# Strassen's seven block products from the third chunk on instead of the fourth, in the gated stages of three chains

## The chip, the cores and the metric

The kernel runs on one core of one Trainium2 chip. Its engines are PE (TensorE, matrix products into PSUM), DVE (VectorE), ACT (ScalarE), POOL (GpSimd) and SP (SyncE, which here issues the DMAs). The metric is the device time of one execution in microseconds (us); lower is better.

## The reference

Three blocks of a network follow each other on an activation x of 512 tokens by 1024 features. The first is left alone by the change. The second has two layers, the third one. Each of these three layers ends with the same gated feed-forward part, with 2816 hidden features:

```python
h2 = rms_norm(x, g_ffn[layer])
gate = jnp.einsum('bsd,df->bsf', h2, w_gate[layer])
up = jnp.einsum('bsd,df->bsf', h2, w_up[layer])
x = x + jnp.einsum('bsf,fd->bsd', jax.nn.silu(gate) * up, w_down[layer])
```

In the third block gate and up come out of one matrix, and the rest is the same. All of it is float32.

## The kernel before

**Chains.** Each of the three layers ends in a stage that is called a chain here: an output projection (class Rows), the norm, the gated part (class Seven), and the down projection (Rows again). Each engine has its own list of instructions, written out by hand in the methods multiply (PE), round (ACT), rest (DVE) and load (SP). An engine works through its list in order; semaphores hold it back until what it needs is there.

**Float32 on PE.** Each operand is split into two parts, hi and lo. ACT makes hi by a copy that rounds (round, round_block, round_tokens), DVE makes lo by subtracting hi (rest, rest_block, rest_tokens), and PE multiplies three times, hi by hi, hi by lo, lo by hi. One such matmul is called a pass below.

**Chunks.** The 2816 hidden features are 11 chunks of 256. A plain chunk has its gate half and its up half, each with 2 tiles of 128 features by 8 blocks of 128 input features by 3 passes: 96 passes that stream 512 columns (lines 237 to 239). It goes to four PSUM banks, and behind it DVE scales the banks by the norm (line 795), ACT takes the SiLU (line 778) and DVE multiplies (line 805). The counter `made` counts the tiles so finished.

**Seven products.** The last chunks are done in Strassen's way: the input (1024 features by 512 tokens) and the weights of a chunk are cut into quarters, and seven products of sums of quarters give gate and up. One product has 2 tiles by 4 blocks by 3 passes, 24 passes of 256 columns (lines 1070 to 1072), so a chunk has 168. Products are numbered through, n = 7q + j: q is the chunk among those done so, j the place in it (FIRST_FIRST, FIRST_SUM, ALL_BUT_ONE, SECOND_FIRST, UP_SUM, LAST, ALL are 0 to 6).

**What the first product needs.** DVE first norms the input (normalize, 8 instructions, line 1105) and makes four sums of quarters (sum_tokens, lines 1116 to 1121). Seven token operands, four of them sums, are then split into hi and lo (round_tokens on ACT, line 1135; rest_tokens on DVE, line 1140). The weights need sums of their own (combine_first, combine_up, combine_three, lines 1145 to 1155), and each block is split (round_block line 1090, rest_block line 1100). In the chunk that is first, PE waits before every product for a count of split token operands, and before product 0 that is five of the seven:

```python
        if q == 0:
            pe.wait_ge(self.sum_split, {self.SECOND_FIRST: 6, self.ALL: 7}.get(j, 5))
```

The normed input is there only after the norm's root, which is known while PE works on chunk 0; the finish of chunk 0 (finish(0, 0)) stands ahead of normalize on DVE.

**Slots of the weights.** The hi and lo of the blocks have four slots, two of them left by the gate half of the ring and two by the up half. A block is split three products ahead (AHEAD = 3), but not before the product that had its slot is done:

```python
        if n >= end - 2:
            return 2 * self.up_slot + end - 1 - n
        return (2 * self.gate_slot + n) % 4
```

```python
            act.wait_ge(self.multiplied, self.slot_before(n) + 1)
```

`slot_before(n)` is the last product before n in the same slot, so mostly n - 4. The last two blocks take the slots of the up half, because the gate half goes to the down projection. With 8 chunks there are 56 products, and block 54 takes the slot that product 51 had. PE also waits, before the products 2, 4, 5 and 6 of a chunk, until ACT has copied earlier results out of the banks (keep, line 1170): before j = 4 for the copy of j = 2, before j = 5 for the copy of j = 1. In round, the copy of j = 2 stands behind round_block(n + 3) of the turn with j = 2, so at the end of a chain behind the split of block 54.

**Loads.** SP brings weights for the plain chunks in units of 1 MB and for the products in four blocks of 512 KB a chunk. The first four blocks wait until the last plain chunk's halves are split, because some lie where those were.

Of the kernel before, what the change touches and what calls it, by code (L numbers as in the profile page):

```python
# [36 lines left out]
class Core:  # L37
# [38 lines left out]
    def work(self, at, *dims):  # L76
        return self.cut(WORK_AT + at, *dims)
# [140 lines left out]
def walk(engine, n, visit, ahead=None, first=None):  # L218
    if ahead and first is None:
        ahead(0)  # L220
    first = first or 0
    bodies = max(n - first - 2, 0) // 2
    if bodies:
        with engine.Fori(0, bodies) as i:
            for j in range(2):
                if ahead:
                    ahead(2 * i + first + j + 1)
                visit(2 * i + first + j, (first + j) % 2)
    for c in range(first + 2 * bodies, n):
        if ahead:  # L230
            ahead(c + 1)
        visit(c, c % 2)
# [31 lines left out]
CT = CHUNK_COLS // P  # L264
# [439 lines left out]
class Gated:  # L704
    SEMS = ("scaled", "silus", "made", "biased", "convolved", "conv_steps")
    STARTS = {"made": CT + 1}
    PLAIN = FF_CHUNKS

    def __init__(self, ring, norm, gate_w, up_w, hidden, conv, sems):
        self.core, self.norm, self.weights, self.hidden = ring.core, norm, (gate_w, up_w), hidden  # L710
        self.taps, self.width, self.bias = conv if conv else (None, 0, None)
        self.conv = conv
        self.units = ring.take((self.PLAIN,) * 2, (CT * self.PLAIN,) * 2)
        self.scaled, self.silus, self.made, self.biased, self.convolved, self.conv_steps = sems
# [3 lines left out]
    def load(self, sp):  # L718

        def visit(c, j):  # L720
            for half, w in enumerate(self.weights):
                self.units.load(sp, c, half, KD, w(0, c * CHUNK_COLS, CHUNK_COLS, KD))
        walk(sp, self.PLAIN, visit)

# [8 lines left out]
    def multiply(self, pe):  # L733
# [18 lines left out]
        def visit(c, j):  # L752
            pe.wait_ge(self.made, CT * c + 1)
            for half in range(2):
                units.wait_split(pe, c, half)
                for m in range(CT):
                    for k in range(KD):
                        mm = self.passes(j, half, m, k)
                    units.used(mm, half)
        walk(pe, self.PLAIN, visit, first=1)  # L760

# [119 lines left out]


class Seven(Gated):
    PLAIN = 3
    SEMS = Gated.SEMS + ("in_11", "in_12_0", "in_12_1", "in_21_0", "in_21_1", "in_22_0", "in_22_1", "normed", "sums", "half_used",
                         "sum_rounded", "sum_split", "combined", "rounded", "split", "multiplied", "kept", "gate_added",
                         "up_added", "high_added", "low_silus", "high_silus")
# [7 lines left out]
    def __init__(self, ring, norm, gate_w, up_w, hidden, conv, sems):  # L895
# [14 lines left out]
        self.sum_first, self.sum_three = work(22528, K, H), work(23552, K, H)  # L910
        first_free = CT * self.PLAIN * T
        self.h = work(first_free, KD, T)
# [9 lines left out]
        self.gate_low, self.up_low, self.gate_high, self.up_high = (work(KF * T + n * T, 2, H) for n in range(4))  # L922
        self.chunks = FF_CHUNKS - self.PLAIN
        self.total = self.PRODUCTS * self.chunks
# [2 lines left out]
        return divmod(n, self.PRODUCTS)  # L927

    def parity(self, q):
        return (q + 1) % 2  # L930

    def raw_of(self, n):
        q, j = self.of(n)
# [274 lines left out]
    def round(self, act, following):  # L1208
        units, norm = self.units, self.norm
        norm.split(act, lambda: units.round(act, 0, 1, CT))  # L1210
        norm.squares(act)
        units.round(act, 1, 0, CT)
        norm.take_root(act)
        units.round(act, 1, 1, CT)
        self.activate(act, 0, 0)
        units.round(act, 2, 0, CT)
        for i in range(3):
            self.round_tokens(act, i)
        self.activate(act, 1, 1)
        units.round(act, 2, 1, CT)  # L1220
        self.round_block(act, 0)
        self.round_block(act, 1)
        self.activate(act, 2, 0)
        self.round_tokens(act, 3)
        self.round_tokens(act, 4)
        self.round_block(act, 2)
        self.round_tokens(act, 5)
        self.round_tokens(act, 6)
        for n in range(self.total):
            q, j = self.of(n)  # L1230
            if j == 1:
                self.keep(act, q, self.FIRST_FIRST)
            if j == 3:
                self.keep(act, q, self.ALL_BUT_ONE)
            if j == 5:
                self.keep(act, q, self.UP_SUM)
            if n + self.AHEAD < self.total:
                self.round_block(act, n + self.AHEAD)
            if j == 0 and q:
                self.silu_high(act, q - 1)  # L1240
            if j == 4:
                self.keep(act, q, self.FIRST_SUM)
            if j == 6:
                self.silu_low(act, q)
            if n == self.total - 2:
                act.wait_ge(self.multiplied, self.total - 2)
                following.round_first(act)
        self.silu_high(act, self.chunks - 1)
        act.wait_ge(self.multiplied, self.total)

    def rest(self, dve, following):
        units, norm = self.units, self.norm
        norm.residuals(dve, lambda: units.rest(dve, 0, 1))
        norm.sum_squares(dve)
        units.rest(dve, 1, 0)
        norm.mean(dve)
        norm.invert(dve)
        units.rest(dve, 1, 1)
        self.finish(dve, 0, 0)
        self.normalize(dve)  # L1260
        self.sum_tokens(dve)
        units.rest(dve, 2, 0)
        for i in range(3):
            self.rest_tokens(dve, i)
        self.finish(dve, 1, 1)
        units.rest(dve, 2, 1)
        self.combine_first(dve, 0)
        self.rest_block(dve, 0)
        self.rest_block(dve, 1)

        def between(dve):
            self.combine_up(dve, 0)
            self.combine_three(dve, 0)
            self.rest_tokens(dve, 3)
            self.rest_tokens(dve, 4)
            self.rest_block(dve, 2)
        self.finish(dve, 2, 0, between)
        self.rest_tokens(dve, 5)
        self.rest_tokens(dve, 6)
        for n in range(self.total):  # L1280
            q, j = self.of(n)
            if n + self.AHEAD < self.total:
                self.rest_block(dve, n + self.AHEAD)
            more = q + 1 < self.chunks
            if j == 0 and q:
                self.make_low(dve, q - 1)
            if j == 1:
                self.combine_all(dve, q)
            if j == 2 and more:
                self.combine_first(dve, q + 1)  # L1290
            if j == 3:
                if q:
                    self.make_high(dve, q - 1)
                if more:
                    self.combine_up(dve, q + 1)
            if j == 4 and more:
                self.combine_three(dve, q + 1)
            if j == 5:
                self.add_gate(dve, q)
            if j == 6:  # L1300
                self.add_high(dve, q)
                self.add_up(dve, q)
            if n == self.total - 2:
                following.rest_first(dve)
        self.make_low(dve, self.chunks - 1)
        self.make_high(dve, self.chunks - 1)
# [693 lines left out]
def attend_layer(core, scratch_at, ident, pr, q_at, k_at, q_split, k_hi, k_lo, v_of, bias_of, out_of, width, scale, dve_from,  # L2000
# [44 lines left out]
    with stage(nc, "split_turned", "rounded", "rested", "scored", "biased", "exp_done", "turned", "stored_act", "stored_dve",  # L2045
# [103 lines left out]
        def _(dve):  # L2149
# [16 lines left out]
            for j in range(0 if begun else early):  # L2166
                rest(j)
# [1049 lines left out]
class Rope:  # L3217
# [4 lines left out]
    def heads(self, engine, steps, t, at, parity):  # L3222
        x = self.pr[:, t, at:at + D_A].rearrange("p (h d) -> p h d", d=DH)
        rotate(engine, steps, x, self.cos64[:, t, :], self.sin64[:, t, :], self.tmp[parity])
# [1967 lines left out]
```

## Time and profile before

| what | value |
|---|---|
| median of 3 runs | 3069.82 us (3066.98 to 3070.37) |
| profiled execution, its own time | 3067.94 us |
| its span, first to last instruction | 3066.1 us |
| PE busy | 2969.0 us, 97% of the span |
| DVE busy | 1941.2 us, 63% |
| ACT busy | 1378.1 us, 45% |
| mean granted clock of PE | 0.991 |

The profiled execution's time is 1.8 us longer than its span and 1.9 us below the median. PE is busy nearly all the time, so what counts is what PE does and where it stands still. The granted clock is the share of PE's full clock (2.4 GHz) that it was given; it has two levels, 1.00 and 0.50.

### The profile page before, as it was taken

The page shows a single profiled execution, that of the slowest core. Times are in us where ns is not written, and L with a number is a line of the kernel's source. Part 1 is how long each engine was busy: PE and PEld are TensorE (multiplying, and loading weights), DVE is VectorE, ACT ScalarE, POOL GpSimd, SP SyncE. Part 2 cuts the span into 40 slices and gives each one's busy share as a digit, 9 for nine tenths or more (in the row PEclk, how much of TensorE's full clock was granted, in tenths as well). Part 3 has the DMA queues.
Part 4 walks back from the last instruction along what each step waited for, and adds up shares of the span by engine and source line. Part 5 has one row for each costly group of instructions (what it writes and reads, how often), then busy time and mean ns, then how long its engine had stood idle before and what let it go on. Part 6 is the DMA issues. An engine that isn't in the chain of part 4 may idle for free. (4 is left out here: it accounts for less than half of the span.)

```text
span 3066.1 us, 42546 instructions
## 1 busy us (share of the span) xinstructions
PE 2969.0 (97%) x16614; PEld 2552.1 (83%) x16614; DVE 1941.2 (63%) x2816; ACT 1378.1 (45%) x1977; POOL 292.4 (10%) x270
## 2 busy tenths in 40 slices
PE   8999999999999999999989999999999999999998
PEld 6788888888788899888878999888767889789987
DVE  4465766547775886359775885376646675488732
ACT  3454433334374454244573454246544535245532
POOL 0010000006400000009100000000200113200000
PEclk9999999999999999999999999999999999999999
DMA  4312223222122333222123332323234442532321
GB/s 163 97 43 69 95 83 110 88 88 88 50 53 87 108 106 104 96 85 84 39 66 99 111 111 83 98 93 127 83 125 166 136 149 71 179 110 91 104 96 62
DMA packets 186858, 298.54 MB, mean 97 GB/s; under 512 B 12941, under 2 KB 112992, under 8 KB 186041
## 3 DMA queue, kind: packets, MB, share of 16 engines
q1 hardware_dynamic: 186681, 296.12, 29.7%
q8 instruction: 119, 1.95, 0.3%
q14 instruction: 58, 0.48, 0.0%
HBM read 272.87 MB, written 14.80 MB: 94 GB/s over the span
## 5 line engine op out<-in xcount | busy, mean ns | idle before, releaser
L308 DVE TENSOR_TENSOR w_lo<-ring,w_hi 128x2048 fp32r<-128x2048 f32 (+2 forms) x176 | 400.9, 2278 | 239.1 <-ACT w_hi L302 239.0
L302 ACT ACTIVATE w_hi<-ring 128x2048 fp32r<-128x2048 f32 (+2 forms) x176 | 331.4, 1883 | 295.9 <-PE psum L239 281.4
L237 PE MATMUL psum<-h_hi,w_hi 128*128 128x512 f32 x1120 | 444.4, 397 | 3.3 <-SPq L109 2.7
L239 PE MATMUL psum<-h_hi,w_lo 128*128 128x512 f32 x1120 | 436.8, 390 | 0.0
L238 PE MATMUL psum<-h_lo,w_hi 128*128 128x512 f32 x1120 | 436.6, 390 | 0.0
L237 PE MATMUL psum<-s_hi,w_hi 128*128 128x512 f32 x1024 | 401.8, 392 | 7.8 <-DVE w_lo L308 2.2
L239 PE MATMUL psum<-s_hi,w_lo 128*128 128x512 f32 x1024 | 401.7, 392 | 0.0
L238 PE MATMUL psum<-s_lo,w_hi 128*128 128x512 f32 x1024 | 400.4, 391 | 0.0
L237 PE MATMUL psum<-w_hi,h_hi 128*128 128x512 f32 (+2 forms) x736 | 286.3, 389 | 3.7 <-DVE residual L2955 2.6
L416 DVE TENSOR_TENSOR s_lo<-work,s_hi 128x1024 fp32r<-128x1024 f32 x63 | 77.9, 1236 | 320.6 <-ACT s_hi L410 320.5
L239 PE MATMUL psum<-w_hi,h_lo 128*128 128x512 f32 (+2 forms) x736 | 278.9, 379 | 0.0
L238 PE MATMUL psum<-w_lo,h_hi 128*128 128x512 f32 (+2 forms) x736 | 278.6, 378 | 0.0
L237 PEld LDWEIGHTS psum<-h_hi,w_hi 128*128 128x128 f32 x1120 | 210.7, 188 | 56.8 <-issue 11.0
L238 PEld LDWEIGHTS psum<-h_lo,w_hi 128*128 128x128 f32 x1120 | 210.8, 188 | 44.8 <-issue 2.4
L239 PEld LDWEIGHTS psum<-h_hi,w_lo 128*128 128x128 f32 x1120 | 210.5, 188 | 44.7
L237 PEld LDWEIGHTS psum<-s_hi,w_hi 128*128 128x128 f32 x1024 | 192.3, 188 | 53.0 <-DVE w_lo L308 4.6
L410 ACT ACTIVATE s_hi<-work 128x1024 fp32r (+1 forms) x63 | 66.7, 1059 | 369.2 <-PE psum L239 356.5
L238 PEld LDWEIGHTS psum<-s_lo,w_hi 128*128 128x128 f32 x1024 | 192.3, 188 | 42.5
L239 PEld LDWEIGHTS psum<-s_hi,w_lo 128*128 128x128 f32 x1024 | 192.3, 188 | 41.6
L1072 PE MATMUL psum<-h_hi,w_lo 128*128 128x256 f32 x768 | 217.5, 283 | 0.0
L1070 PE MATMUL psum<-h_hi,w_hi 128*128 128x256 f32 x768 | 217.4, 283 | 0.0
L1071 PE MATMUL psum<-h_lo,w_hi 128*128 128x256 f32 x768 | 217.3, 283 | 0.0
(578 smaller groups left out, 5816.4 us busy)
## 6 DMA issues: line engine op xcount, KB each, us to landing
ring<-in_w_in SPq DMA_DIRECT2D x66, 1024.0 KB, 5.1
ring<-in_w_down SPq DMA_DIRECT2D x33, 1024.0 KB, 5.0
ring<-in_w_up SPq DMA_DIRECT2D x28, 1024.0 KB, 5.1
ring<-in_w_out SPq DMA_DIRECT2D x16, 1024.0 KB, 5.0
ring<-in_w_gate SPq DMA_DIRECT2D x24, 512.0 KB, 4.5
ring<-in_w_ffn_down SPq DMA_DIRECT2D x11, 1024.0 KB, 4.9
ring<-in_w_ffn_in SPq DMA_DIRECT2D x20, 512.0 KB, 4.0
ring<-in_w_up SPq DMA_DIRECT2D x16, 512.0 KB, 3.9
```

The lines of the kernel that those rows point to most:

```text
L237: nc.tensor.matmul(bank, l_hi, r_hi, start=start, stop=False)
L238: nc.tensor.matmul(bank, l_hi, r_lo, start=False, stop=False)
L239: return nc.tensor.matmul(bank, l_lo, r_hi, start=False, stop=stop)
L302: self.core.nc.scalar.activation(hi, self.core.raw(s, a)[:, :, 0:n], ACT.Copy).then_inc(r.rounded[s], 1)
L308: self.core.nc.vector.tensor_tensor(lo, self.core.raw(s, a)[:, :, 0:n], hi.bitcast(F32), ALU.subtract).then_inc(r.split[s], 1)
L410: self.core.nc.scalar.activation(self.core.s_hi[:, s, :, :], self.src[:, bass.ds(4 * c + 2 * half, 2), :], ACT.Copy).then_inc(self.source_ ...
L416: return self.core.nc.vector.tensor_tensor(self.core.s_lo[:, s, :, :], self.src[:, bass.ds(4 * c + 2 * half, 2), :], self.core.s_hi[:, s, ...
L1070: core.nc.tensor.matmul(bank, l_hi, r_hi, start=first, stop=False, skip_group_check=True)
L1071: core.nc.tensor.matmul(bank, l_hi, r_lo, start=False, stop=False, skip_group_check=True)
L1072: mm = core.nc.tensor.matmul(bank, l_lo, r_hi, start=False, stop=(k == K - 1), skip_group_check=True)
```

## The change

The number of plain chunks goes from 3 to 2, so that 9 chunks instead of 8 are done by seven products, 63 products instead of 56. The third plain chunk's splits, SiLU and finish go from the lists of ACT and DVE, and what stood between the halves of chunk 2's finish now stands between those of chunk 1's. `parity`, which tells the two buffers of the weights' blocks apart, is written so that the last chunk keeps its buffer; the first one then begins in the other.

```diff
 class Seven(Gated):
-    PLAIN = 3
+    PLAIN = 2
...
     def parity(self, q):
-        return (q + 1) % 2
+        return (self.chunks - 1 - q) % 2
...
         units.round(act, 1, 1, CT)
         self.activate(act, 0, 0)
-        units.round(act, 2, 0, CT)
         for i in range(3):
             self.round_tokens(act, i)
-        self.activate(act, 1, 1)
-        units.round(act, 2, 1, CT)
         self.round_block(act, 0)
         self.round_block(act, 1)
-        self.activate(act, 2, 0)
+        self.activate(act, 1, 1)
         self.round_tokens(act, 3)
         self.round_tokens(act, 4)
         self.round_block(act, 2)
...
         self.finish(dve, 0, 0)
         self.normalize(dve)
         self.sum_tokens(dve)
-        units.rest(dve, 2, 0)
         for i in range(3):
             self.rest_tokens(dve, i)
-        self.finish(dve, 1, 1)
-        units.rest(dve, 2, 1)
         self.combine_first(dve, 0)
         self.rest_block(dve, 0)
         self.rest_block(dve, 1)
...
             self.rest_tokens(dve, 3)
             self.rest_tokens(dve, 4)
             self.rest_block(dve, 2)
-        self.finish(dve, 2, 0, between)
+        self.finish(dve, 1, 1, between)
         self.rest_tokens(dve, 5)
         self.rest_tokens(dve, 6)
```

On DVE, in the third chain, behind the four sums of token quarters, this stood before (sum2, sum1 and sum4 are split token operands, line 308 is the lo of a plain half, lines 795 and 805 are the finish of a plain chunk, line 1145 is the first sum of weights, line 1100 the lo of a block; numbers behind a name are those of buffers):

```order
L308 TENSOR_TENSOR w_lo_57<-ring_51,w_hi_56 128x2048
L1140 TENSOR_TENSOR sum2_lo_I-24752_24754<-work_53,sum2_hi_I-24752_24753 128x1024
L1140 TENSOR_TENSOR sum1_lo_I-24752_24756<-work_53,sum1_hi_I-24752_24755 128x1024
L1140 TENSOR_TENSOR sum4_lo_I-24752_24758<-work_53,sum4_hi_I-24752_24757 128x1024
L795 TENSOR_TENSOR psum<-psum,work_53 128x512 x3
L805 TENSOR_TENSOR work_53<-work_53,psum 128x512
L795 TENSOR_TENSOR psum<-psum,work_53 128x512
L805 TENSOR_TENSOR work_53<-work_53,psum 128x512
L308 TENSOR_TENSOR w_lo_57<-ring_51,w_hi_56 128x2048
L1145 TENSOR_TENSOR work_53<-ring_51 128x1024
L1100 TENSOR_TENSOR w_lo_57<-ring_51,w_hi_56 128x1024
L1100 TENSOR_TENSOR w_lo_57<-work_53,w_hi_56 128x1024
```

At the same place of the third chain DVE now has this, down to the token operands 3 and 4 that complete the five (h_lo on line 1140, two instructions):

```order
L1140 TENSOR_TENSOR sum2_lo_I-25016_25018<-work_53,sum2_hi_I-25016_25017 128x1024
L1140 TENSOR_TENSOR sum1_lo_I-25016_25020<-work_53,sum1_hi_I-25016_25019 128x1024
L1140 TENSOR_TENSOR sum4_lo_I-25016_25022<-work_53,sum4_hi_I-25016_25021 128x1024
L1145 TENSOR_TENSOR work_53<-work_53,ring_51 128x1024
L1100 TENSOR_TENSOR w_lo_57<-ring_51,w_hi_56 128x1024
L1100 TENSOR_TENSOR w_lo_57<-work_53,w_hi_56 128x1024
L795 TENSOR_TENSOR psum<-psum,work_53 128x512 x2
L1155 TENSOR_TENSOR work_53<-work_53 128x1024
L1150 TENSOR_TENSOR work_53<-work_53 128x1024
L1140 TENSOR_TENSOR h_lo_55<-work_53,h_hi_54 128x4x256 x2
```

Two splits of plain halves and one whole finish are gone from between the sums and the token operands; all the rest stands in the order in which it stood.

On ACT, at the same place of the third chain, this stood before (line 302 is the hi of a plain half, line 1135 the hi of a token operand, line 778 the SiLU, line 1090 the hi of a block):

```order
L302 ACTIVATE w_hi<-ring 128x2048
L1135 ACTIVATE sum_hi_I-24752_24753<-work 128x1024
L1135 ACTIVATE sum_hi_I-24752_24755<-work 128x1024
L1135 ACTIVATE sum_hi_I-24752_24757<-work 128x1024
L778 ACTIVATE work<-psum 128x512 x2
L302 ACTIVATE w_hi<-ring 128x2048
L1090 ACTIVATE w_hi<-ring 128x1024
L1090 ACTIVATE w_hi<-work 128x1024
L778 ACTIVATE work<-psum 128x512 x2
L1135 ACTIVATE h_hi<-work 128x4x256 x2
```

ACT's list at this place is now:

```order
L1135 ACTIVATE sum_hi_I-25016_25017<-work 128x1024
L1135 ACTIVATE sum_hi_I-25016_25019<-work 128x1024
L1135 ACTIVATE sum_hi_I-25016_25021<-work 128x1024
L1090 ACTIVATE w_hi<-ring 128x1024
L1090 ACTIVATE w_hi<-work 128x1024
L778 ACTIVATE work<-psum 128x512 x2
L1135 ACTIVATE h_hi<-work 128x4x256 x2
```

Here too only the plain halves' splits and one SiLU pair are gone. At the end of a chain the lists read as before, but the numbers shift by seven: of 63 products, block 61 takes the slot of the up half that product 59 had, and block 62 the one that product 58 had.

## Rows read from the trace of the kernel before

**Rows 1.** The page, busy time by engine.

```profile
PE 2969.0 (97%) x16614; PEld 2552.1 (83%) x16614; DVE 1941.2 (63%) x2816; ACT 1378.1 (45%) x1977; POOL 292.4 (10%) x270
```

**Rows 2.** Stretches: PE busy and clock; then busy PE, PEld, DVE, ACT, POOL, clock.

```profile
2716.88:2738.64 21.76, 21.76 (x97) 1.00 0.16 49
2780.60:2920.60 140.00, 140.00 (x1178) 140.00 (x1177) 108.02 (x109) 72.39 (x91) 0.00 (x0) 1.00 0.31 99
```

**Rows 3.** Timeline of PE, third chain: start, us, line, operands, idle before.

```profile
2738.42 0.39 PE L239 MATMUL psum<-h_hi,w_lo 128*128 128x512 f32 x1
...
2760.56 0.28 PE L1070 MATMUL psum<-h_hi,w_hi 128*128 128x256 f32 x1
...
2766.15 0.28 PE L1072 MATMUL psum<-sum_hi_I-24752_24755,w_lo 128*128 128x256 f32 x1
2766.68 0.36 PE L1070 MATMUL psum<-sum_hi_I-24752_24753,w_hi 128*128 128x256 f32 x1 [0.25 <-issue]
...
2921.02 0.28 PE L1072 MATMUL psum<-h_hi,w_lo 128*128 128x256 f32 x1
2921.36 0.51 PE L237 MATMUL psum<-s_hi,w_hi 128*128 128x512 f32 x1
```

**Rows 4.** Timeline of DVE ahead of the third chain's product 0.

```profile
2726.06 5.38 DVE L1105 SCALAR_TENSOR_TENSOR work<-residual,constants,work 128x512 f32<-128x512 f32 x8
...
2735.13 1.23 DVE L1121 SCALAR_TENSOR_TENSOR work<-work 128x1024 f32<-128x1024 f32 x1
...
2738.47 1.22 DVE L1140 TENSOR_TENSOR sum_lo_I-24752_24754<-work,sum_hi_I-24752_24753 128x1024 fp32r<-128x1024 f32 x1
...
2740.74 1.22 DVE L1140 TENSOR_TENSOR sum_lo_I-24752_24758<-work,sum_hi_I-24752_24757 128x1024 fp32r<-128x1024 f32 x1
...
2753.25 1.29 DVE L795 TENSOR_TENSOR psum<-psum,work 128x512 f32<-128x512 f32 x2
2754.45 1.22 DVE L1155 TENSOR_TENSOR ring<-ring 128x1024 f32<-128x1024 f32 x1
...
2756.72 2.35 DVE L1140 TENSOR_TENSOR h_lo<-work,h_hi 128x1024 fp32r<-128x1024 f32 x2
```

**Rows 5.** Timeline of ACT around the third chain's product 0.

```profile
2736.39 1.06 ACT L1135 ACTIVATE sum_hi_I-24752_24753<-work 128x1024 fp32r<-128x1024 f32 x1 [6.45 <-DVE work L1121]
...
2765.98 0.60 ACT L1170 ACTIVATE work<-psum 128x512 f32<-128x512 f32 x1 [1.31 <-DVE work L805]
```

**Rows 6.** Timeline of DVE, the same place in the first and the second chain.

```profile
1019.02 5.38 DVE L1105 SCALAR_TENSOR_TENSOR work<-residual,constants,work 128x512 f32<-128x512 f32 x8
...
1049.68 2.35 DVE L1140 TENSOR_TENSOR h_lo<-work,h_hi 128x1024 fp32r<-128x1024 f32 x2
...
1683.16 5.38 DVE L1105 SCALAR_TENSOR_TENSOR work<-residual,constants,work 128x512 f32<-128x512 f32 x8
...
1713.82 2.36 DVE L1140 TENSOR_TENSOR h_lo<-work,h_hi 128x1024 fp32r<-128x1024 f32 x2
```

**Rows 7.** DMA issues of the page: count, KB each, us to landing.

```profile
ring<-in_w_ffn_in SPq DMA_DIRECT2D x20, 512.0 KB, 4.0
```

**Rows 8.** PE after idle time: a stretch (all engines, then granted clock), and timeline.

```profile
2238.60:2242.00 3.40, 3.19 (x8) 2.52 (x9) 0.96 (x1) 1.91 (x1) 0.23 (x2) 0.50 0.58 210
...
2238.81 0.79 PE L237 MATMUL psum<-h_hi,w_hi 128*128 128x512 f32 x1 [2.68 <-SPq L109]
...
2242.22 0.39 PE L239 MATMUL psum<-h_hi,w_lo 128*128 128x512 f32 x1
```

**Rows 9.** Timeline of ACT in the third chain's last chunk.

```profile
2909.86 1.06 ACT L1090 ACTIVATE w_hi<-work 128x1024 fp32r<-128x1024 f32 x1 [3.98 <-PE psum L1072]
2910.83 0.58 ACT L1170 ACTIVATE work<-psum 128x512 f32<-128x512 f32 x1
...
2914.31 0.60 ACT L1170 ACTIVATE work<-psum 128x512 f32<-128x512 f32 x1 [1.95 <-DVE work L1206]
```

**Rows 10.** Timeline of DVE in the same chunk.

```profile
2913.53 0.69 DVE L1206 TENSOR_TENSOR work<-work 128x512 f32<-128x512 f32 x1
```

## Prediction

> **What bounds the kernel now.** The page first: PE is busy for 97% of the span [rows 1], so DVE and ACT matter only where PE waits for them. Next the windows view of the gated part of the third chain, a plain chunk and seven and a half chunks of products: PE is busy through both, at the full clock [rows 2]. So the stage is bound by PE, and fewer passes are worth their time there. Last the timelines at the seam between plain chunks and products, since the change moves that seam. PE goes into product 0 without a gap [rows 3]. But DVE, which prepares the products, ends the fifth token operand at 2756.72 + 2.35 = 2759.07 [rows 4], and product 0 starts at 2760.56 [rows 3]: 1.5 us of slack after a preparation that began at 2726.06. That is the place to look at: the change lets PE arrive a chunk earlier.
>
> **The term that it is for.** The third plain chunk, from the last pass of the one before (2738.42, and 0.23 for that pass) to product 0 at 2760.56, is 21.91 us [rows 3]; 96 passes alone are 21.76, or 227 ns each [rows 2]. The eight chunks of products run from 2760.56 to 2921.14 (the last pass at 2921.02, and 0.12 for it); one wait inside takes 0.41 (0.53 from 2766.15 to 2766.68, where a pass takes 0.12) [rows 3]. The rest is 160.17 us, so 20.02 a chunk, and 119 ns for each of 168 passes. One chunk exchanged gives 21.91 - 20.02 = 1.89 us, and no more: an eighth fewer columns, but a pass of 256 columns costs 5% more than half of one of 512.
>
> The Trainium skill, page "TensorE: Matmul & The Clock Gate", section "Back-to-back issue gap", gives an isolated matmul at the full clock its columns over 2.4 GHz plus 2.5 ns. By that a plain chunk would be 96 x 215.8 = 20.7 us and one of products 168 x 109.2 = 18.3 us, an estimate of 2.4 us gained a chunk, and the total below would be 1.5 us lower; the trace does not agree, with 227 and 119 ns, and the rows are used.
>
> **The wait that it makes.** What PE needs for product 0 starts on DVE with the norming of the input. Nothing ahead of that is changed, so it starts at 2726.06 as now [rows 4]. From there, along DVE's new list:
> - norm and four sums, to the end of the last: 2735.13 + 1.23 - 2726.06 = 10.30 [rows 4];
> - ACT's hi of the first token operand, which waits for the sums, 1.06 and two handings over of 0.03: 1.12 [rows 5]. Before, a plain half's split on DVE covered this; that cover is gone;
> - three token operands, one each 1.14 (2740.74 - 2738.47, halved) [rows 4]: 3.41;
> - the first sum of weights, 1.14;
> - the first two blocks' lo, 1.14 each, and 0.07 more, since ACT can make the second's hi only after that sum: 2.35;
> - two scalings of chunk 1's gate banks, 2754.45 - 2753.25 = 1.20 [rows 4];
> - two sums of weights, 2756.72 - 2754.45 = 2.27 [rows 4];
> - token operands 3 and 4, 2.35 [rows 4].
>
> That is 24.14 us, to 2750.20; PE starts 0.10 after what it waits for (ACT's copy ends at 2765.98 + 0.60, the pass starts at 2766.68) [rows 3, 5], so at 2750.30. It is free at 2738.42 + 0.23 = 2738.65. **PE stands still for 11.65 us.** The work taken off DVE's list ahead of product 0 shortens the preparation from 33.0 to 24.1 us, but takes 21.9 us off the cover. The sum leans on rows alone and on a list without branches, so I hold it to 0.5 us either way. The other chains have the same list and the same step (2726.06 to 2756.72 is 30.66; 1019.02 to 1049.68 and 1683.16 to 1713.82 too) [rows 4, 6], so it happens three times.
>
> Other engines do not move this. ACT's hi of operands 3 and 4 follow the SiLUs of chunk 1 and are there before DVE asks. On SP, the two loads of the plain chunk go, and the first four blocks, which waited for chunk 2's splits, now wait for chunk 1's. Those stand on DVE's list ahead of 2726.06, and the first sum of weights comes at 2740.9, 14.8 us later; a load lands after 4.0 us [rows 7], so the four are there.
>
> Behind the stall one wait goes. Product 2 now waits 0.41 us for a copy that had to wait for the last plain chunk's finish [rows 3, 5]. That finish (a block's lo and four instructions, some 4 us) will start as PE starts, and product 2 comes 2 x 2.86 us after product 0: credit 0.41.
>
> **The clock.** No gap of PE in this trace is as long as 11.65 us. After one of 2.68 us the clock stood at 0.50 while PE was at work again: 8 passes took 2242.22 - 2238.81 = 3.41 us instead of 8 x 0.227, a loss of 1.6 us [rows 8]. I take 1.6 for each stall; ends: 0, should PE come back at full clock, and 3.2, should it stay at half twice as long.
>
> **The end of a chain.** Now block 54 waits on ACT for product 51 (the wait of 3.98 us that ends at 2909.86) [rows 9]. Behind it on ACT stands the copy of j = 2, which ends at 2910.83 + 0.58, 1.55 after that wait; PE needs it only for the product after the next, so it is hidden behind product 52. With 63 products block 61 waits for product 59, and the same copy is needed by product 60, which is next. A pass ends 0.28 after its start and the next starts after 0.12 [rows 3], so PE is ready 0.19 (with the handing over of 0.03) before ACT's wait ends: it waits 0.19 + 1.55 + 0.10 = 1.84 us. Then the copy of j = 1: it ends at 2914.31 + 0.60, 5.05 after the same point, since it waits for a DVE product (2913.53) that stands behind the lo of both last blocks [rows 9, 10]. Product 61 could start 1.65 + 2.86 = 4.51 after that point and gets its copy at 5.15: 0.64 more. Against it, PE's 0.22 at the first matmul of the down projection (2921.02 to 2921.36 less 0.12) [rows 3] is then covered. So 2.48 - 0.22 = 2.26 a chain; ends 0, if the copies slip in ahead, and 2.5.
>
> **Sum.** A chain: -1.89 + 11.65 - 0.41 + 1.6 + 2.26 = +13.2 us; three: +39.6. On the profiled execution's 3067.94 (span 3066.1) that is 3107.6. The median of the runs lies 1.9 above that execution, so 3109.4; I say 3109.
>
> **Rivals.**
> - *The end of a chain stays hidden.* Then 3 x 2.26 less, 3103. For it: now it costs nothing [rows 9]. Against: the slot formula puts the wait one product later, and the copy behind it is for the next product.
> - *More waits than I see, or a long half clock.* Three stalls with 3.2 of clock loss give 3114; a further wait of 1 to 2 us a chain, such as blocks that come late behind a stalled DVE, gives 3116 to 3120. Against: DVE is busy for only 108 of 140 us among the products [rows 2].
> - *Product 0 starts on time*, because preparation isn't what holds it. Then only -1.89 - 0.41 a chain remain, -6.9, so about 3063 (faster by 0.22%), or 3070 with the end's wait. It would take DVE's 24.1 us to shrink to 12.5; break-even lies at a stall near 2 us without the end's wait and near 0 with it. Each of the rows summed is an instruction that stays, so little speaks for it.
>
> **Chances.** Forecast (stall and end's wait, 3104 to 3115): 0.70. End hidden (3099 to 3104): 0.13. More waits or clock (3115 to 3121): 0.13. On time: 0.03. Others: 0.01. The range that leaves out no more than 2 in 10 is 3100 to 3117: low from a hidden end and little clock loss, high from the full clock loss and one more small wait. Counting 0.2% (6 us) as what a measurement can tell from no change: faster 0.01, same 0.02, slower 0.97.
>
> **What the new profile would show.** PE: three gaps of 11 to 12 us, each between the last 512-column pass of chunk 1 and the first of 256, ended by DVE's line 1140; behind each a short stretch at clock 0.50. DVE without idle time through it, but for 1.1 us ahead of the first token operand. At each chain's end two PE gaps near 1.8 and 0.6 us, ahead of products 60 and 61, ended by ACT's line 1170. Chunks of 20.0 us between, nine a chain. I am wrong if PE waits less than 10 us at the seam, if DVE waits there for a load, or if the last products follow each other without a gap.

## The result, and the profile after

| | before | after |
|---|---|---|
| median of the runs | 3069.12 us (4 runs, 3066.98 to 3070.37) | 3118.05 us (4 runs, 3117.32 to 3118.68) |
| profiled execution | 3067.94 us | 3117.61 us |
| its span | 3066.1 us | 3115.7 us |
| mean granted clock of PE | 0.991 | 0.983 |

The ratio is 1.016, with a 95% interval from 1.0147 to 1.0172. The change makes the kernel 48.9 us slower. The forecast was slower by 39.6, 3109 in a range up to 3117: direction and main cause hold, and the size falls just outside.

The page of the changed kernel, first busy time by engine, then the group of the products' passes that collects the idle time:

```profile
PE 2982.2 (96%) x16830; PEld 2571.5 (83%) x16830; DVE 1966.0 (63%) x2840; ACT 1394.2 (45%) x2004; POOL 293.1 (9%) x270
...
L1070 PE MATMUL psum<-h_hi,w_hi 128*128 128x256 f32 x864 | 248.0, 287 | 39.8 <-DVE h_lo L1140 34.9
```

PE has 216 passes more than in [rows 1], as it should: three chains, each with 168 in place of 96. But 39.8 us of idle time stand ahead of one line of the products, 34.9 of them ended by DVE's split of a token operand.

The timeline of PE in the third chain, the places that answer to [rows 3] (start, us, line, operands, idle before and what ended it):

```profile
2770.89 0.39 PE L239 MATMUL psum<-h_hi,w_lo 128*128 128x512 f32 x1
2782.83 0.55 PE L1070 MATMUL psum<-h_hi,w_hi 128*128 128x256 f32 x1 [11.55 <-DVE h_lo L1140]
...
2956.23 0.28 PE L1072 MATMUL psum<-h_hi,w_lo 128*128 128x256 f32 x1
2958.14 0.39 PE L1070 MATMUL psum<-h_hi,w_hi 128*128 128x256 f32 x1 [1.63 <-ACT work L1170]
...
2960.99 0.28 PE L1072 MATMUL psum<-h_hi,w_lo 128*128 128x256 f32 x1
2961.64 0.39 PE L1070 MATMUL psum<-sum_hi_I-25016_25021,w_hi 128*128 128x256 f32 x1 [0.37 <-ACT work L1170]
...
2967.33 0.28 PE L1072 MATMUL psum<-h_hi,w_lo 128*128 128x256 f32 x1
2967.45 0.40 PE L237 MATMUL psum<-s_hi,w_hi 128*128 128x512 f32 x1
...
3090.42 0.40 PE L239 MATMUL psum<-s_hi,w_lo 128*128 128x512 f32 x1
```

Three things are to be seen. Product 0 comes 11.94 us after the pass ahead of it, so PE waits 11.71. Ahead of products 60 and 61 it waits 1.79 and 0.53 (1.91 and 0.65 less 0.12 for a pass; the idle time in brackets is 0.16 less, since a pass is drawn with 0.28). And the down projection begins with no wait at all: 0.12 from the last product's pass to its first, where before it was 0.34 [rows 3].

The other two chains, the same place, show the same seam; their passes before it start at 1030.76 and 1711.87:

```profile
1030.76 0.39 PE L239 MATMUL psum<-h_hi,w_lo 128*128 128x512 f32 x1
1042.70 0.55 PE L1070 MATMUL psum<-h_hi,w_hi 128*128 128x256 f32 x1 [11.56 <-DVE h_lo L1140]
...
1711.87 0.39 PE L239 MATMUL psum<-h_hi,w_lo 128*128 128x512 f32 x1
1724.09 0.55 PE L1070 MATMUL psum<-h_hi,w_hi 128*128 128x256 f32 x1 [11.83 <-DVE h_lo L1140]
```

DVE in the third chain ahead of product 0 (answers to [rows 4]):

```profile
2758.53 5.38 DVE L1105 SCALAR_TENSOR_TENSOR work<-residual,constants,work 128x512 f32<-128x512 f32 x8
...
2769.95 1.23 DVE L1140 TENSOR_TENSOR sum_lo_I-25016_25018<-work,sum_hi_I-25016_25017 128x1024 fp32r<-128x1024 f32 x1 [1.13 <-ACT sum_hi_I-25016_25017 L1135]
...
2780.38 2.35 DVE L1140 TENSOR_TENSOR h_lo<-work,h_hi 128x1024 fp32r<-128x1024 f32 x2
```

From the norm's start to the fifth token operand's end: 2782.73 - 2758.53 = 24.20 us, and 1.13 of it idle. PE starts 0.10 later.

Windows of the changed kernel (length, PE busy, passes in brackets, granted clock; the last two numbers are DMA's share and GB/s): first the stretch behind the stall and the products after it, then 110 us of the down projection in the chains 3, 1 and 2:

```profile
2782.83:2787.23 4.40, 4.40 (x20) 0.50 0.00 0
2787.25:2955.00 167.75, 167.75 (x1410) 1.00 0.31 101
...
2971.00:3081.00 110.00, 110.00 (x473) 1.00 0.24 84
1231.00:1341.00 110.00, 110.00 (x473) 1.00 0.27 90
...
1916.00:2026.00 110.00, 110.00 (x473) 1.00 0.30 97
```

The same 110 us of the down projection before the change, chains 3, 1 and 2, and below them the last of its 528 passes in the timeline of the third chain:

```profile
2925.00:3035.00 110.00, 110.00 (x482) 1.00 0.25 84
1219.00:1329.00 110.00, 110.00 (x482) 1.00 0.26 88
...
1885.00:1995.00 110.00, 110.00 (x482) 1.00 0.31 98
...
3042.11 0.40 PE L239 MATMUL psum<-s_hi,w_lo 128*128 128x512 f32 x1
```

This is what the prediction did not have. At full clock, without idle time, and with code that the change does not touch, PE does 473 passes of the down projection in 110 us, where it did 482. In the third chain, from the last product's pass to the last pass of the down projection, 121.09 us (2921.02 to 3042.11) became 123.09 (2967.33 to 3090.42).

**Where the time went**, on the profiled executions, +49.7 us, all three chains together, with the predicted term behind each:
- seam: 35.4 (11.71, 11.99, 11.71); predicted 35.0
- chunk exchanged, and the wait ahead of product 2, which is gone: -5.7 and -1.2; predicted the same
- half clock behind the stall: 1.8, 2.4 and 2.1, together 6.3 (third chain: 2782.83 to 2967.45 is 184.62; less 2.32 of waits and 9 chunks of 20.02); predicted 4.8
- waits at the end of a chain: 3 x 2.32 = 7.0; predicted 7.4
- down projection: 3 x 2.00 = 6.0; predicted -0.7
- the rest: 1.9, in pieces of either sign. Between the end of the third down projection and the end of the span lie 25.3 us (3090.42 to 3115.7) where there were 24.0 (3042.11 to 3066.1); other stretches together became 0.9 shorter. The largest piece is one stretch behind the first of the three chains, which the changed kernel ran at half clock and the kernel before did not. Its timeline of PE there, at the beginning and the end of the stretch and behind it:

```profile
1363.91 0.45 PE L238 MATMUL psum<-w_lo,h_hi 128*128 128x296 f32 x1
...
1367.34 0.30 PE L237 MATMUL psum<-w_hi,h_hi 128*128 128x296 f32 x1
...
1368.42 0.30 PE L239 MATMUL psum<-w_hi,h_lo 128*128 128x296 f32 x1
```

From 1363.91 to 1367.34 fourteen passes of 296 columns take 3.43 us, 0.245 each, and from 1367.34 to 1368.42 eight take 1.08, 0.135 each: about 1.5 us lost. The change does not touch this place. Ahead of it PE had waited 1.94 us and then done eight passes of one column, in the kernel before as in the changed one. Which of such stretches a kernel gets is not the same in all the kernels below, and I found no rule for it.

### The profile page after: what moved, and what is told of

Same layout as the page of the kernel before. It is cut to its first block and busy times, and to the rows that moved or that the text cites. A ratio compares the mean times of both kernels' runs of the same rounds, so it can differ in the third digit from the quotient of the medians.

```text
span 3115.7 us, 43092 instructions
## 1 busy us (share of the span) xinstructions
PE 2982.2 (96%) x16830; PEld 2571.5 (83%) x16830; DVE 1966.0 (63%) x2840; ACT 1394.2 (45%) x2004; POOL 293.1 (9%) x270
## 5 line engine op out<-in xcount | busy, mean ns | idle before, releaser
L308 DVE TENSOR_TENSOR w_lo<-ring,w_hi 128x2048 fp32r<-128x2048 f32 (+2 forms) x170 | 387.2, 2278 | 241.4 <-ACT w_hi L302 241.3
L237 PE MATMUL psum<-h_hi,w_hi 128*128 128x512 f32 x1024 | 406.8, 397 | 3.3 <-SPq L109 2.7
L239 PE MATMUL psum<-h_hi,w_lo 128*128 128x512 f32 x1024 | 399.6, 390 | 0.0
L238 PE MATMUL psum<-h_lo,w_hi 128*128 128x512 f32 x1024 | 399.5, 390 | 0.0
L1070 PE MATMUL psum<-h_hi,w_hi 128*128 128x256 f32 x864 | 248.0, 287 | 39.8 <-DVE h_lo L1140 34.9
L1071 PE MATMUL psum<-h_lo,w_hi 128*128 128x256 f32 x864 | 247.1, 286 | 0.0
L1072 PE MATMUL psum<-h_hi,w_lo 128*128 128x256 f32 x864 | 247.1, 286 | 0.0
L237 PEld LDWEIGHTS psum<-h_hi,w_hi 128*128 128x128 f32 x1024 | 192.8, 188 | 52.3 <-issue 10.1
L238 PEld LDWEIGHTS psum<-h_lo,w_hi 128*128 128x128 f32 x1024 | 192.9, 188 | 41.3 <-issue 2.4
L239 PEld LDWEIGHTS psum<-h_hi,w_lo 128*128 128x128 f32 x1024 | 192.7, 188 | 40.8
```

Of the source, the lines that this page charges most:

```text
L237: nc.tensor.matmul(bank, l_hi, r_hi, start=start, stop=False)
L238: nc.tensor.matmul(bank, l_hi, r_lo, start=False, stop=False)
L239: return nc.tensor.matmul(bank, l_lo, r_hi, start=False, stop=stop)
L308: self.core.nc.vector.tensor_tensor(lo, self.core.raw(s, a)[:, :, 0:n], hi.bitcast(F32), ALU.subtract).then_inc(r.split[s], 1)
L1070: core.nc.tensor.matmul(bank, l_hi, r_hi, start=first, stop=False, skip_group_check=True)
L1071: core.nc.tensor.matmul(bank, l_hi, r_lo, start=False, stop=False, skip_group_check=True)
```

## The experiments

Theory A, formed on the traces: the down projection is slower because PE now enters it without a wait. Its rival: something else in the changed stage (loads, slots, the seam) slows it, or it differs from run to run. Theory B is the prediction's: the seam is the length of DVE's list. Each ratio is to the kernel before, timed beside that kernel.

| run | median us | ratio to before (95%) |
|---|---|---|
| changed kernel | 3118.05 | 1.0160 (1.0147 to 1.0172) |
| e1, other slots | 3102.61 | 1.0107 (1.0086 to 1.0127) |
| e2, wait put back | 3112.12 | 1.0138 (1.0116 to 1.0159) |
| e3, before with no wait | 3080.97 | 1.0037 (1.0025 to 1.0049) |
| e4, tokens first | 3112.98 | 1.0141 (1.0122 to 1.0159) |
| e5, list by need | 3089.11 | 1.0068 (1.0054 to 1.0081) |
| e6, sums on POOL | 3096.76 | 1.0088 (1.0075 to 1.0102) |

**e1: the last blocks in other slots.** The changed kernel, with all slots turned by one, so that the last two blocks follow products four before them; the waits of the first four are fitted to it.

```diff
     def weight_slot(self, n):
-        end = self.total
-        if n >= end - 2:
-            return 2 * self.up_slot + end - 1 - n
-        return (2 * self.gate_slot + n) % 4
+        return (2 * self.gate_slot + n + 1) % 4
...
```

> The changed kernel, with the slots of the blocks turned by one so that the last two blocks fall on the up half by the plain rule and block 61 waits for product 57 instead of 59. The end-of-chain theory: the PE gaps of 1.79 and 0.53 us ahead of products 60 and 61 go, 3 x 2.3 = 7.0 us. Start theory (the pace of the passes in the down projection depends on whether PE had to wait at its start): PE again reaches the down projection before its operands, waits some 0.2 us, and the pace goes back from 233.1 to 229.3 ns, 3 x 2.0 us more: 3105. Rival (the slower pace belongs to 63 products or to the other stretches before it): the pace stays at 233.1 and the time is 3111. If the gaps stay, 3118.

It came to 3102.6, 15.4 below the changed kernel. Timeline of PE at the end of the third chain:

```profile
2955.89 0.28 PE L1069 MATMUL psum<-h_hi,w_lo 128*128 128x256 f32 x1
2956.23 0.50 PE L237 MATMUL psum<-s_hi,w_hi 128*128 128x512 f32 x1
...
3076.96 0.40 PE L239 MATMUL psum<-s_hi,w_lo 128*128 128x512 f32 x1
```

The two waits ahead of products 60 and 61 are gone. The down projection begins with its wait again (0.34), and from the last product's pass to its last it takes 121.07 us, as before the change. Waits and pace explain 3 x (2.32 + 2.02) = 13.0 of the 15.4. The seam stays as it was, so the slower passes do not come from it.

**e2: the changed kernel, and a wait ahead of the down projection.** DVE splits the first unit of the down projection's weights behind the loop of the products instead of in it, so PE waits for it; the two waits at the end of the chain stay.

```diff
-            if n == self.total - 2:
-                following.rest_first(dve)
+        following.rest_first(dve)
         self.make_low(dve, self.chunks - 1)
```

> The changed kernel, with DVE's lo of the down projection's first source and weights put behind the two last sums of the gated part, so that PE must wait about 1.5 us for it at the start of the down projection; the gaps ahead of products 60 and 61 stay. Start theory: the pace goes back to 229.3 ns, which gives 2.0 us a chain for the 1.5 that it costs: 3116 to 3117. Rival (the pace belongs to 63 products): 233.1 stays, and the wait is added: 3122 to 3123.

Timeline of PE, third chain:

```profile
2965.04 0.28 PE L1072 MATMUL psum<-h_hi,w_lo 128*128 128x256 f32 x1
2966.63 0.50 PE L237 MATMUL psum<-s_hi,w_hi 128*128 128x512 f32 x1 [1.31 <-DVE w_lo L308]
...
3087.37 0.40 PE L239 MATMUL psum<-s_hi,w_lo 128*128 128x512 f32 x1
```

PE waits 1.47 us, and then does the stage in 120.74 (2966.63 to 3087.37), against 122.97 in the changed kernel (2967.45 to 3090.42). Wait and stage together are 0.76 shorter than the stage alone was. That is 2.3 us for three chains. The median fell by 5.9, with runs from 3110.1 to 3117.9; what is beyond 2.3 is not explained by this edit.

**e3: the kernel before, without the wait.** Six passes of 256 columns into a PSUM bank that nothing reads follow the last product, so that PE is at work until the down projection's first operand is there. Nothing else is changed; ACT, DVE and SP have the same lists.

```diff
+        if n == self.total - 1:
+            for i in range(6):
+                mm = core.nc.tensor.matmul(core.bank(4 * ((q + self.PLAIN) % 2) + 3)[:, 0:H], l_hi, r_hi, start=True, stop=True,
+                                           skip_group_check=True)
         mm.then_inc(self.multiplied, 1)
```

> The kernel before, with six more passes of 256 columns into an unused bank behind the last product of each chain (0.71 us), so that PE comes to the down projection after its operands are there. Start theory: no wait at the start, the pace goes from 229.3 to 233.1 ns, 3 x 2.0 us, beside 3 x (0.71 - 0.22) = 1.5 us of passes: 7.5 us over the kernel before, 3076.6. Rival (the pace belongs to 63 products): 229.3 stays, 1.5 us over the kernel before, 3070.6.

Timeline of PE, first a place behind the first chain, then the end of the third chain and the last pass of the stage that follows:

```profile
1352.22 0.45 PE L238 MATMUL psum<-w_lo,h_hi 128*128 128x296 f32 x1
...
1357.65 0.45 PE L239 MATMUL psum<-w_hi,h_lo 128*128 128x296 f32 x1
...
2928.41 0.28 PE L1072 MATMUL psum<-h_hi,w_lo 128*128 128x256 f32 x1
2928.53 0.88 PE L1075 MATMUL psum<-h_hi,w_hi 128*128 128x256 f32 x6
2929.25 0.40 PE L237 MATMUL psum<-s_hi,w_hi 128*128 128x512 f32 x1
...
3052.22 0.40 PE L239 MATMUL psum<-s_hi,w_lo 128*128 128x512 f32 x1
```

Six passes of 0.12 us slow the 528 that follow: 122.97 us from first to last (2929.25 to 3052.22), in a kernel that has no stall. That decides for theory A. The six passes and the slower stage are 3 x (0.72 - 0.22 + 2.22) = 8.2 us, and the median is 11.6 above that of the kernel before timed beside it, 3069.36. Of the 3.4 that are left, 2.5 lie at the first place: 22 passes in 5.43 us, 0.247 each instead of 0.135, as above in the changed kernel.

How far theory A reaches: in all eight kernels, in each of the three chains, the stage takes 120.7 to 120.8 us from first pass to last where PE waited ahead of it (before, e1, e2, e5, e6), and 122.97 where its first pass came 0.12 us after one of 256 columns (after, e3, e4). But to come without a wait is not enough. The first block has a stage of 528 such passes too, and in the kernel before PE enters it without a wait, behind passes of 512 columns:

```profile
548.46 0.39 PE L239 MATMUL psum<-h_hi,w_lo 128*128 128x512 f32 x1
548.69 0.40 PE L237 MATMUL psum<-s_hi,w_hi 128*128 128x512 f32 x1
...
553.97 0.40 PE L239 MATMUL psum<-s_hi,w_lo 128*128 128x512 f32 x1
```

Its first 23 passes, up to its first wait, take 5.28 us, 230 ns each, near the faster pace of 229 and not the slower of 233. So the slower pace is shown where passes of 512 columns follow passes of 256 without a wait; whether it is the change of size that counts is not shown.

**e4: all five token operands ahead of the weights' sums.** The changed kernel with another order of DVE's and ACT's lists at the seam, the same instructions.

```diff
-        for i in range(3):
+        for i in range(5):
             self.round_tokens(act, i)
         self.round_block(act, 0)
         self.round_block(act, 1)
         self.activate(act, 1, 1)
-        self.round_tokens(act, 3)
-        self.round_tokens(act, 4)
         self.round_block(act, 2)
...
-        for i in range(3):
+        for i in range(5):
             self.rest_tokens(dve, i)
+        self.rest_block(dve, 0)
         self.combine_first(dve, 0)
-        self.rest_block(dve, 0)
-        self.rest_block(dve, 1)
 
         def between(dve):
+            self.rest_block(dve, 1)
             self.combine_up(dve, 0)
             self.combine_three(dve, 0)
-            self.rest_tokens(dve, 3)
-            self.rest_tokens(dve, 4)
-            self.rest_block(dve, 2)
         self.finish(dve, 1, 1, between)
+        self.rest_block(dve, 2)
```

> The changed kernel, with all five token operands split ahead of the first sum of weights, and block 2 behind chunk 1's finish. DVE theory (the wait at the seam is the sum of DVE's list): product 0 comes 5.8 us earlier, so PE stands 5.8 us instead of 11.7; product 1 then waits 0.6 and product 2 3.1 us for the rest of the same list, so 9.5 us a chain instead of 11.7, and 3118 - 6.6 = 3111.5. Rival (product 0 waits for its block or for a load): the gap ahead of product 0 stays at 11.7 us, and the time at 3118.

Timeline of PE, third chain:

```profile
2766.45 0.39 PE L239 MATMUL psum<-h_hi,w_lo 128*128 128x512 f32 x1
2772.58 0.55 PE L1070 MATMUL psum<-h_hi,w_hi 128*128 128x256 f32 x1 [5.74 <-DVE w_lo L1100]
...
2782.82 0.47 PE L1070 MATMUL psum<-sum_hi_I-25016_25017,w_hi 128*128 128x256 f32 x1 [2.77 <-ACT work L1170]
```

PE waits 5.90 us ahead of product 0. That is what theory B gives: 11.71 less the 1.14, 1.14, 1.20 and 2.27 of the instructions that now stand behind is 5.96. The wait of 0.6 that was expected ahead of product 1 did not come, since product 0 itself ran slower, 4.49 us (2772.58 to 2777.07) instead of 2.86, behind the stall. Ahead of product 2 PE waits 2.93 in this chain, and some 1.8 and 2.4 in the other two. There it waits for the copy of product 0's result on ACT (2782.15 + 0.57). Chunk 1's finish, which that copy needs, had ended on DVE at 2780.37 + 0.69 = 2781.06; the copy came 1.1 us later, straight behind splits that stand ahead of it on ACT and had waited there for DVE's sum of weights (line 1150, to 2778.25). So this second wait belongs to both lists.

**e5: the list in the order of need.** The changed kernel with slots in which, as in e1, the last two blocks follow products four before them, and DVE's and ACT's lists written so that each operand is made only ahead of its own product; PE waits for j + 1 token operands ahead of product j, and the copies of products 0 and 2, which go to tiles that chunk 0 has left, no longer wait for chunk 1's finish. No work is left out.

```diff
-            pe.wait_ge(self.sum_split, {self.SECOND_FIRST: 6, self.ALL: 7}.get(j, 5))
+            pe.wait_ge(self.sum_split, j + 1)
...
         norm.invert(dve)
+        self.combine_first(dve, 0)
         units.rest(dve, 1, 1)
         self.finish(dve, 0, 0)
         self.normalize(dve)
         self.sum_tokens(dve)
-        for i in range(3):
-            self.rest_tokens(dve, i)
-        self.combine_first(dve, 0)
         self.rest_block(dve, 0)
+        self.rest_tokens(dve, 0)
+        self.rest_tokens(dve, 1)
         self.rest_block(dve, 1)
+        self.sum_second(dve)
 
         def between(dve):
+            self.combine_three(dve, 0)
+            self.rest_tokens(dve, 2)
+            self.rest_block(dve, 2)
+            self.rest_tokens(dve, 3)
+            self.rest_block(dve, 3)
             self.combine_up(dve, 0)
-            self.combine_three(dve, 0)
-            self.rest_tokens(dve, 3)
             self.rest_tokens(dve, 4)
-            self.rest_block(dve, 2)
+            self.rest_block(dve, 4)
+            self.sum_fourth(dve)
         self.finish(dve, 1, 1, between)
...
```

> The changed kernel with DVE's list at the seam written in the order in which the products need it: each token operand split only ahead of its own product (PE waits for 1, 2, ... 7 of them instead of 5, 5, 5, 6, 5, 5, 7), the first sum of weights ahead of the norm's last plain split, the copies of the first two products no longer waiting for the finish of chunk 1 (they go to other tiles), and slots so that the last two blocks do not follow a product of two before. Nothing is left out. Theory (the seam is bound by DVE's list alone, and its length ahead of a product is the sum of its instructions): product 0 is ready at 8.9 us after the norm (norm 5.4, two sums 2.3, block 0's lo 1.1, one token operand 1.1, less 1.0 of slack in handing over), before PE comes; the rest of the list is pressed into the first seven products, where about 4 us of waiting are left ahead of products 2 to 6 in place of 11.7 ahead of product 0; the two gaps at a chain's end go as in the run with other slots. From that run's 3102.6: less 3 x 7.7 = 3079, and less some of the half clock behind the stall (2 us a chain), so 3073 to 3080, 3076. Rival (something other than DVE's list holds PE there, such as loads or the split blocks' slots): PE still stands still for over 9 us a chain, 3095 to 3103.

It came to 3089.1, 29 below the changed kernel, and 13 above the 3076 that was expected. Timeline of PE, third chain, then a window from product 0 to the end of product 5 (us, PE, PEld, DVE, ACT, POOL, clock):

```profile
2751.75 0.28 PE L1069 MATMUL psum<-h_hi,w_hi 128*128 128x256 f32 x1
...
2758.82 0.36 PE L1069 MATMUL psum<-sum_hi_I-25016_25017,w_hi 128*128 128x256 f32 x1 [1.21 <-ACT work L1182]
...
2767.37 0.36 PE L1069 MATMUL psum<-h_hi,w_hi 128*128 128x256 f32 x1 [2.60 <-issue]
...
2773.64 0.36 PE L1069 MATMUL psum<-sum_hi_I-25016_25021,w_hi 128*128 128x256 f32 x1 [1.95 <-issue]
```

```profile
2751.75:2776.40 24.65, 18.89 (x144) 18.28 (x143) 23.80 (x24) 14.96 (x18) 0.00 (x0) 0.93 0.17 56
```

Product 0 starts without a gap, as expected, so it was the list up to the fifth token operand that held it. The waits ahead of products 2, 4 and 5 are 5.76 + 3 x 0.16 = 6.2 us, not 4; that is 6.6 of the 13 us on three chains, and the clock of 0.93 over this window says that a part of the half clock stayed too. DVE is busy for 23.80 of the 24.65 us in which PE does six products that need 17.2, so most of the work is only moved, from one wait to several: the last block's lo for product 6 (line 1099) ends at 2772.14 + 1.22 = 2773.36 on DVE, and six products without a wait would end at 2751.75 + 17.16 = 2768.91, so that DVE's list alone leaves some 4.5 us. The rest is ACT's. The first wait is ended by ACT's copy (line 1182), which stands in ACT's list behind a block's split, and the two that the view leaves at "issue" also end 0.10 us after such a copy (2766.69 + 0.58 and 2772.96 + 0.58). For product 4 DVE's part was done at 2762.39 + 1.23 = 2763.62, and the copy stood on ACT behind splits that waited for DVE's next sum. Copies ahead of those splits were not tried; an estimate from these rows is that they would give back up to 1.7 us a chain.

**e6: three of the weights' sums on POOL.** As e5, with the first chunk's combine_three, combine_up and combine_all made by POOL.

```diff
+    def on_pool(self, pool):
+        v = self.core.nc.gpsimd
+        self.combine_three(pool, 0, v)
+        pool.wait_ge(self.combined, 2)
+        self.combine_up(pool, 0, v)
+        self.combine_all(pool, 0, v)
```

> As the kernel ordered by need, and the other three sums of weights of the first chunk (two of 128x1024 ahead of products 2 and 4, one ahead of product 6) are made by POOL instead of DVE. Nothing is left out. Theory: DVE's list loses 3 x 1.14 = 3.4 us a chain at the place where it is late, so of some 4 us of waiting 0.5 to 1.5 are left; with -1.89 for the exchanged chunk a chain then comes out between -1.4 and +1 against the kernel before: 3064 to 3071, about the time of before (3068 to 3069). Rival: POOL's sums come later than DVE's would have, or slow DVE down beside them, and the waits stay: as the kernel ordered by need or above, 3076 and more.

It came to 3096.8, 7.7 above e5. The rival was right. Timeline of DVE, third chain (the norm, and the lo of a block), and of POOL:

```profile
2743.89 9.58 DVE L1104 SCALAR_TENSOR_TENSOR work<-residual,constants,work 128x512 f32<-128x512 f32 x8
...
2770.11 3.43 DVE L1099 TENSOR_TENSOR w_lo<-work,w_hi 128x1024 fp32r<-128x1024 f32 x1
...
2743.74 2.40 POOL L1160 TENSOR_TENSOR work<-work 128x1024 f32<-128x1024 f32 x1 [71.27 <-DMA work<-in_w_ffn_in]
2746.22 2.73 POOL L1165 TENSOR_TENSOR work<-work 128x1024 f32<-128x1024 f32 x1
2769.13 3.32 POOL L1171 TENSOR_TENSOR work<-work 128x1024 f32<-128x1024 f32 x1 [20.19 <-DVE w_lo L1099]
```

Windows of the norm on DVE alone, with the number of its instructions seen in each (one that spans both is counted in both):

```profile
2743.80:2749.00 5.20, 5.12 (x2) 1.00 0.36 123
2749.00:2753.50 4.50, 4.47 (x7) 1.00 0.00 0
```

While POOL makes its two sums, DVE gets through little more than one of its eight norm instructions; afterwards they go at their usual pace. DMA is not the cause, though it was busy in the first window and not in the second: in e5, without POOL, the norm's eight instructions take 5.38 us (2739.10 to 2744.48) at a DMA share of 0.37. The norm takes 9.58 us instead of 5.38 [rows 4], and one block's lo 3.43 instead of 1.22, so DVE loses 6.4 us where POOL takes 3.4 from it. The balance of +3.0 a chain is near the +2.6 by which the run is slower. The Trainium skill, page "SBUF — State Buffer", section "Who interferes with whom", says that a DVE instruction with two inputs in SBUF contends with a GpSimd instruction that reads SBUF, over a port pair that works as an exclusive lock. These rows agree: DVE's lo, 1.22 us elsewhere, took 3.43 where POOL's sum of 3.32 overlapped it.

## Why the prediction came out as it did

- **What bounds the kernel:** right. PE's passes and waits account for nearly all of the difference, and the products run at 119 ns a pass as before (1410 in 167.75 us).
- **The exchanged chunk, -1.89:** right; it could not be more than that.
- **The wait at the seam, 11.65:** right in place, cause and size: 11.71, 11.99, 11.71. DVE's list took 24.20 us where the sum of rows said 24.14; e4 moved the wait by reordering the lists alone, and e5 with PE's count of token operands fitted to the order.
- **The wait ahead of product 2, -0.41:** right, no gap is left there.
- **The half clock, 1.6 (0 to 3.2):** right in kind, a little small: it measured 1.8 to 2.4. In the third chain 20 passes took 4.40 us at clock 0.50, where 20 of 0.119 us take 2.4. On three chains that is 1.5 us more than forecast.
- **The end of a chain, 1.84 and 0.64:** they measured 1.79 and 0.53, ended by the copies on ACT, as said; e1 removed both by the slots alone.
- **The step that failed** stands at the end of that part: "Against it, PE's 0.22 at the first matmul of the down projection [...] is then covered. So 2.48 - 0.22 = 2.26 a chain; ends 0 [...] and 2.5." The wait was covered, but that is no gain: without it the 528 passes behind it go slower, and the net was +2.00 a chain instead of -0.22. That is 6.7 us on three chains; e1 and e2 (wait back, pace back) and e3 (wait taken from the kernel before, pace lost) show it. With the term at +2.00 the sum would have been 46.3 and the forecast 3116. What is left of the miss is the half clock's 1.5 us and the rest of 1.9, for which the sum had no term.
- **The rivals:** the end was not hidden, and product 0 did not start on time. The case "more waits or a long half clock", 3115 to 3121, names the right time mostly for another reason: no further wait was found, and the half clock was longer by 1.5 us in all.
- **Break-even:** the prediction put it at a stall near 2 us. Even e5, with product 0 on time and no wait at the chain's end, keeps 6.2 us of waits a chain, some 4.5 of them DVE's, and no order of the list tried here made the ninth chunk of products pay.

## What to carry to other kernels

An exchange of work on the bounding engine is worth no more than the cover it leaves for the preparation behind it: here 1.9 us of shorter work took away 21.9 us of cover. Add up the preparing engine's list first; reordering it spreads a wait but does not remove work. And a small wait that vanishes need not be a gain: compare the pace of what follows, by counts in windows of equal length. Moving sums to an idle engine pays only if it does not hold up the engine that it relieves.

## What was not expected of the hardware

- **Two paces of one stage.** The down projection's 528 passes of 512 columns took 120.75 us from first to last (2921.36 to 3042.11) where PE had waited 0.22 us or more ahead of it (before, e1, e2, e5, e6), and 122.97 where it came straight from passes of 256 columns (after, e3, e4), at a granted clock of 1.00 in both. Behind passes of 512 columns, in the first block, an entry without a wait did not slow it (5.28 us for 23 passes). The pace holds for the whole stage: 482 or 473 passes in 110 us. What in PE or its weight loads keeps it is open.
- **DVE beside POOL.** With POOL at two sums in SBUF, DVE's norm stretched from 5.38 to 9.58 us (e6).
- **Half clock far from the edit.** In e3 and in the changed kernel, passes of 296 columns at a place far from the edit ran at some 0.246 us instead of 0.135 for 3 to 6 us; before did them at full clock. A sum over rows of one execution has no term for this, and it is worth 1.5 to 2.5 us here.
